# Window keys of the second sample group queued behind the last page tile on the Sync queue

## The chip, the core and the metric

The kernel runs on one core of one Trainium2 chip. Its metric is the device time in microseconds of one execution; several runs are taken and their median is given. One execution was also recorded by the hardware profiler, and all rows below are from that recording, with times counted from the start of its span.

## What is computed

The reference is one inference step of a decoder trunk of two layers (DEPTH is 2), for a prompt of 256 tokens and for eight samples of four new tokens each, which carry a cache of 1024 past positions. Every layer does, for both:

```
z = einsum(x, w_in) + b_in                    # queries, keys, values, gates
y_nsa = nsa_mixer(...)                        # compressed, selected and window attention over paged keys
y_dil = dilated_mixer(...)                    # three dilated windows
x = layer_norm(ALPHA * x + mixed @ w_o)
x = layer_norm(ALPHA * x + square(relu(x @ w_ff1)) @ w_ff2)
```

The change touches the loads of the first mixer's sample part. That part reads, per sample, eight pages of 128 positions (compressed keys and values, selected keys and values), and 512 rows of window keys and values that lie apart from the pages in `cache_nsa_win`.

## The kernel before

The program is one hand-ordered stream for each engine; semaphores join them. SyncE (SP) and GpSimd (POOL) issue most loads, each from its own queue, in the order in which they stand in the code; an instruction that waits holds back all that stands behind it on its engine.

The eight samples are worked on as two groups of four. Each group has 16 page tiles, so that tiles 0 to 15 belong to the first group and tiles 16 to 31 to the second. A page tile is two pages of one sample, in 128 partitions; it comes as two loads of 192 KB. `load_tile(t)` stands on both issuing engines: SP's returns at once for odd `t` (line 603), POOL's for even `t` (line 886), so that SP loads the even tiles and POOL the odd ones. There are eight slots for page tiles (four in `pages`, two in `qd`, two in `yT`), and a slot is free when the tile eight earlier has been used: SP waits at lines 612 and 614 for `kst` and `rg` of tile t-8. Tile 30 goes to the slot in `yT` that tile 22 had. Tile 32 is no cache page: it is the prompt's own keys and values, written to the output earlier and read back by SP at line 769.

For every tile, `second_tile(t)` on TensorE (PE) first transposes the selected keys (two transposes, `kst`), then the compressed ones (four transposes of `regrouped`, `cmpt`), which ScalarE's (ACT) `regroup(t)` at line 1023 has copied out of the slot. ACT and VectorE (DVE) copy the results out of PSUM (`keep_keys`, line 1033, and `keep_cmp`, line 1459).

For the second group, PE does tiles 24 to 31 in one row, then the four transposes of tile 32, then `window_keys(0..3)`: 16 transposes of the window keys of its four samples, which lie in `kv_ring[1]`. These are the four loads of 256 KB that `load_kv(3)` issues at line 643. It waits at line 634 until the attention values of the first sample of the first group are used up (`dn_pv`), since these were in the same buffer. After the window keys come the window scores and then `compress`, the matmuls of the compression network.

In SP's queue, `load_kv(3)` stands between tile 28 and tile 30 (tile 29 and tile 31 are POOL's). Behind them stand tile 32's load at line 769, and then `gate_unit(0)`, which waits for `compress`. POOL's queue goes on, after tile 31, with the values of the second group (`load_kv(4)`, line 907: eight loads of 64 KB and one of 256 KB).

Of the kernel before, what the change touches and what calls it, by code (L numbers as in the profile page):

```python
# [250 lines left out]
def build(nc, x_prompt, x_sample, cache_nsa_kv, cache_nsa_win, cache_dil_w128, cache_dil_w512, cache_dil_w2048,  # L251
# [11 lines left out]
    with ExitStack() as ctx:  # L263
# [288 lines left out]
        def _(sp):  # L552
# [41 lines left out]
            for l in range(layers):  # L594
                ld = bass.ds(l, 1)

                def page(b, m):
                    v = sp.value_load(ptab[0:1, 8 * b + m:8 * b + m + 1], min_val=0, max_val=n_pool - 1)
                    return flat[bass.ds(l * n_pool + v, 1)]

                def load_tile(t):

                    if t % 2 != 0:
                        return
                    s = t % PG_SLOTS
                    if t < 2:
                        sp.wait_ge(dd_pv.sem, dd_pv.after(l, 0))
                        sp.sem_inc(sp_steps, 1)
                    if t in (4, 5):
                        sp.wait_ge(mg_mm.sem, mg_mm.after(l, 0))  # L610
                        sp.sem_inc(sp_steps, 1)
                    sp.wait_ge(kst.sem, kst.after(l, t - 7))
                    sp.sem_inc(sp_steps, 1)
                    sp.wait_ge(rg.sem, rg.after(l, max(t - 7, 0)))
                    sp.sem_inc(sp_steps, 1)
                    b, m = 4 * (t // 16) + t % 4, t % 16 // 4
                    for h in range(2):
                        sp.dma_start(pg_slot[s][64 * h:64 * h + 64], page(b, 2 * m + h)[:, :, 0:3].rearrange(  # L618
                            "o (q s) c h d -> (o q) s (c h d)", s=2)).then_inc(pg_rdy[s].sem, 16)
# [36 lines left out]
                def load_kv(k):  # L656
                    kv_free(k)
                    buf = kvring[:, k % 2]
                    if k < 6 and k % 3 == 0:
                        for i in range(4):  # L660
                            kv_dma(k, buf[:, 512 * i:512 * i + 512].rearrange("p (m f) -> p m f", m=4),
                                   cache_nsa_win[ld, 4 * (k // 3) + i, :, 0].rearrange("o (m p) h d -> p (o m) (h d)", p=128))
                    elif k < 8:
                        sp.wait_ge(s_toep.sem, 16)
                        kv_dma(k, toep_nsa[k - 6].rearrange("p (h n) -> p h n", h=4),
                               bass.AP(toep_dram.tensor, 127 + 4 * (k - 6) * 128 * 384, [[383, 128], [128 * 384, 4], [1, 256]]))
                    elif k < 10:
                        for i in range(2):
                            kv_dma(k, buf[:, 768 * i:768 * i + 768].rearrange("p (h n) -> p h n", h=3),
                                   bass.AP(toep_dram.tensor, 127 + (8 + 2 * (k - 8) + i) * 128 * 384, [[383, 128], [4 * 128 * 384, 3], [1, 256]]))  # L670
                    else:
                        load_branches(k - 10, kv_rdy[k % 2])
# [81 lines left out]
                    sp.sem_inc(sp_steps, 1)  # L754
                    load_dil(b, 1, dil_v[b], dv_rdy[b])

                for t in range(24, 29):
                    load_tile(t)
                load_kv(3)
                for t in range(29, 32):  # L760
                    load_tile(t)

                sp.wait_ge(kvp_out.sem, kvp_out.after(l, 16))
                sp.sem_inc(sp_steps, 1)
# [220 lines left out]
        def _(act):  # L985
# [13 lines left out]
            for l in range(layers):  # L999
# [118 lines left out]
                for g in range(2):  # L1118
# [8 lines left out]
                    if g == 0:  # L1127
                        act.wait_ge(tm_ev.sem, tm_ev.after(l, 18))

                        def out_rows(dst, src):  # L1130
                            act.dma_start(dst, src).then_inc(tm_out.sem, 16)

                        out_rows(kv_sample[ld].rearrange("o b t c h d -> (o b t) (c h d)"), tm[0:ND, 2, 0:512])
                        out_rows(win_prompt[ld, 0].rearrange("o (t p) c h d -> p (o t) (c h d)", p=128), tm[:, 0:2, 512:768])
                        out_rows(win_sample[ld, :, WIN - DT:WIN].rearrange("o b t c h d -> (o b) t (c h d)"), tm[0:ND, 2, 512:768])
                        for dg, (w, _) in enumerate(DIL):
                            a = 768 + 512 * dg
                            rows = dil_prompt[dg].shape[2]
                            src = tm[:, 1:2, a:a + 512] if rows == 128 else tm[:, 0:2, a:a + 512]
                            out_rows(dil_prompt[dg][ld, 0].rearrange("o (t p) c h d -> p (o t) (c h d)", p=128), src)  # L1140
                            rows = dil_sample[dg].shape[2]
                            out_rows(dil_sample[dg][ld, :, rows - DT:rows].rearrange("o b t c h d -> (o b) t (c h d)"), tm[0:ND, 2, a:a + 512])

                        roll(cache_dil_w128, d128_sample, slice(0, DB))
# [222 lines left out]
            def squares_before(i):  # L1367

                _, n, b = ROW_TILES[i]
                v = selw[0:n, i]  # L1370
                A.activation(y_rows[i][:, 0:512], bank(b, 0, 512, 0, n), ACT.Square, bias=v[:, 2:3], accum_out=v[:, 4:5])
                A.activation(y_rows[i][:, 512:896], bank(b + 1, 0, 384, 0, n), ACT.Square, bias=v[:, 2:3], accum_out=v[:, 5:6]).then_inc(row_q.sem, 1)

            def squares_last(i):

                _, n, b = ROW_TILES[i]
                v = selw[0:n, i]
                A.activation(y_rows[i][:, 896:1024], bank(b + 1, 384, 128, 0, n), ACT.Square, bias=v[:, 2:3], accum_out=v[:, 6:7]).then_inc(row_q.sem, 1)
# [1424 lines left out]
```

## Time and profile before

| what | value |
|---|---|
| median of 3 runs | 1377.27 us (1375.34 to 1378.55) |
| the profiled execution | 1378.33 us |
| its span, first to last instruction | 1376.7 us |
| PE busy | 1303.3 us, 95% of the span |
| ACT, DVE and POOL busy | 347.5, 636.5 and 159.3 us |
| mean granted clock of PE | 0.990 |

The span is 1.6 us shorter than the time of its execution, and the profiled execution is 1.1 us above the median of the runs. Layer 0 has the stretch around the change at 205 to 232 us, layer 1 at 870 to 898 us.

### The profile page before, as it was taken

What the parts mean: (1) busy time and instruction counts of PE and PEld (TensorE: products, weight loads), DVE (VectorE), ACT (ScalarE), POOL (GpSimd) and SP (SyncE); (2) the same over time, 40 slices, a digit from 0 to 9 for tenths busy, and PEclk for the clock granted to TensorE, in tenths of its full rate; (3) what the DMA queues carried; (4) which work ended last, traced back from release to release, by engine and by line L of the source; (5) the groups of instructions that cost most, each with busy time, mean ns of one, the idle gap of its engine ahead of it and who ended that gap; (6) DMA issues with size and microseconds to landing.
All of it is one profiled execution on the core that took longest, in us unless ns stands there. A gap on an engine that the chain in (4) does not pass through costs nothing.

```text
span 1376.7 us, 26991 instructions
## 1 busy us (share of the span) xinstructions
PE 1303.3 (95%) x10506; PEld 1156.1 (84%) x10506; DVE 636.5 (46%) x1430; ACT 347.5 (25%) x988; POOL 159.3 (12%) x268
## 2 busy tenths in 40 slices
PE   7999878999999999999999998799999999999997
PEld 4799666777767999999989997577777699999997
DVE  2455244534423366654155534454444234765435
ACT  1234143343320222200033333523433012210001
POOL 1102334200000100000101124440000010000000
PEclk9999999999999999999999999999999999999999
DMA  9779955695676469974654786667857537789451
GB/s 273 206 216 251 235 155 129 198 308 197 197 254 215 123 214 303 305 278 153 186 158 134 207 222 199 171 193 234 279 175 225 195 135 237 259 287 337 155 183 36
DMA packets 213275, 289.75 MB, mean 210 GB/s; under 512 B 14282, under 2 KB 201884, under 8 KB 211868
## 3 DMA queue, kind: packets, MB, share of 16 engines
q1 hardware_dynamic: 193813, 190.64, 47.2%
q10 hardware_dynamic: 9287, 72.18, 13.8%
q0 software_dynamic: 10048, 25.19, 7.2%
q8 instruction: 84, 1.38, 0.4%
q14 instruction: 43, 0.35, 0.1%
HBM read 278.07 MB, written 72.49 MB: 255 GB/s over the span
## 4 chain that ended last, share of the span: by engine, by line
PE 88%; DVE 4%; DMA 2%; ACT 2%; issue 2%; SPq 2%; DVEq 0%; ACTq 0%
PE psum L2012 80%; PE psum L2016 9%; DMA yT<-in_cache_nsa_kv 1%; DMA kv_ring<-in_cache_nsa_win 1%; SPq L643 1%; SPq L618 1%; DVE pt L1744 1%; DMA arena<-in_x_sample 0%; DVE logit L1635 0%; ACT arena L1098 0%; DVE logit L1800 0%; DVE logit L1616 0%; ACT pt L1156 0%; DVE arena L1822 0%; ACT logit L1233 0%
## 5 line engine op out<-in xcount | busy, mean ns | idle before, releaser
L2012 PE MATMUL psum<-arena,w_ring 128*128 128x144 f32 (+4 forms) x3040 | 415.3, 295 | 1.7 <-DVE arena L1824 1.7
L2012 PEld LDWEIGHTS psum<-arena,w_ring 128*128 128x128 f32 x3040 | 395.3, 190 | 14.7 <-issue 3.4
L2012 PE MATMUL psum<-xT,w_ring 128*128 128x288 f32 (+1 forms) x1120 | 237.3, 361 | 3.9 <-ACT kt L1265 3.1
L2012 PEld LDWEIGHTS psum<-xT,w_ring 128*128 128x128 f32 x1120 | 181.1, 191 | 40.6 <-issue 6.9
L2012 PE MATMUL psum<-arena 128*128 128x144 f32 (+4 forms) x1114 | 157.6, 302 | 0.1
L2012 PEld LDWEIGHTS psum<-arena 128*128 128x128 f32 (+2 forms) x1114 | 135.6, 189 | 9.5 <-issue 7.4
L2012 PE MATMUL psum<-pt,w_ring 128*128 128x144 f32 (+2 forms) x432 | 67.5, 298 | 1.5 <-ACT logit L1083 1.1
L2012 PEld LDWEIGHTS psum<-pt,w_ring 128*128 128x128 f32 x432 | 58.1, 190 | 8.8 <-ACT logit L1083 4.7
L1477 DVE TENSOR_TENSOR arena<-w_ring 128x512 f32<-128x512 f32 x48 | 33.2, 692 | 67.6 <-PE psum L2012 59.7
L970 POOL TENSOR_TENSOR arena<-arena 128x144 f32<-128x144 f32 x24 | 11.7, 489 | 421.4 <-DVE arena L1859 420.1
L1744 DVE COPY pt<-psum 128x512 f32<-128x512 f32 x28 | 19.4, 692 | 85.1 <-PE psum L2016 85.1
L2016 PE MATMUL psum<-ident,regrouped 128*128 128x128 f32 x364 | 56.3, 286 | 2.1 <-ACT regrouped L1023 1.7
L1459 DVE COPY arena<-psum 128x512 f32<-128x512 f32 x58 | 39.8, 688 | 38.0 <-PE psum L2016 37.6
L2016 PEld LDWEIGHTS psum<-ident,regrouped 128*128 128x128 f32 x364 | 44.9, 148 | 7.5 <-issue 3.3
L1480 DVE TENSOR_TENSOR w_ring<-w_ring 128x512 f32<-128x512 f32 x70 | 47.9, 684 | 0.0
L2012 PE MATMUL psum<-pt,arena 128*64 128x128 f32 (+1 forms) x432 | 42.5, 281 | 4.0 <-DVE pt L1744 3.1
L2012 PEld LDWEIGHTS psum<-pt,arena 128*64 128x64 f32 (+1 forms) x432 | 35.1, 148 | 11.2 <-DVE pt L1744 8.0
L2016 PE MATMUL psum<-ident,arena 128*128 128x128 f32 (+3 forms) x222 | 37.1, 287 | 7.8 <-DMA arena<-in_x_sample 7.3
L907 POOL DMA_DIRECT2D w_ring<-in_cache_nsa_kv x64 | 38.4, 600 | 40.6 <-issue 40.6
L1362 ACT COPY arena<-psum 128x144 f32<-128x144 f32 x6 | 1.7, 280 | 163.0 <-PE psum L2012 163.0
L907 POOL DMA_DIRECT2D kv_ring<-in_cache_nsa_kv x64 | 38.1, 596 | 37.2 <-issue 37.2
L2016 PE MATMUL psum<-ident,logit 128*128 128x128 f32 (+2 forms) x210 | 33.5, 293 | 9.4 <-DVE logit L1666 7.5
(353 smaller groups left out, 1778.3 us busy)
## 6 DMA issues: line engine op xcount, KB each, us to landing
w_ring<-in_w_ff SPq DMA_DIRECT2D x64, 1024.0 KB, 6.0
w_ring<-in_w_in SPq DMA_DIRECT2D x44, 1024.0 KB, 6.3
out<-in_cache_dil_w ACTq DMA_DIRECT2D x8, 1984.0 KB
w_ring<-in_w_o SPq DMA_DIRECT2D x8, 1024.0 KB, 7.2
out<-in_cache_nsa_win ACTq DMA_DIRECT2D x8, 992.0 KB
pages<-in_cache_nsa_kv POOLq DMA_DIRECT2D x32, 192.0 KB, 4.6
pages<-in_cache_nsa_kv SPq DMA_DIRECT2D x32, 192.0 KB, 5.1
arena<-in_cache_dil_w SPq DMA_DIRECT2D x46, 128.0 KB, 5.0
```

The lines of the kernel that those rows point to most:

```text
L618: sp.dma_start(pg_slot[s][64 * h:64 * h + 64], page(b, 2 * m + h)[:, :, 0:3].rearrange("o (q s) c h d -> (o q) s (c h d)", s=2)).then_inc( ...
L643: sp.dma_start(dst, src).then_inc(kv_rdy[k % 2].sem, 16)
L907: pool.dma_start(buf[64 * (m % 2):64 * (m % 2) + 64, 256 * (m // 2):256 * (m // 2) + 256].rearrange("p (s f) -> p s f", s=2), page(b, m)[: ...
L970: P.tensor_tensor(relu[:, 0, half(t)], res[:, 0, half(t)] if c == 1 else relu[:, 0, half(t)], res[:, c, half(t)], ALU.add).then_inc(added. ...
L1362: A.copy(p1_kept, bank(bank_set(q)[0], 0, HALF)).then_inc(p1_ev.sem, 1)
L1459: V.tensor_copy(cmp_cols(t), bank(b).rearrange("p (f n h j) -> p f j h n", f=4, n=8, h=2)).then_inc(t_ev.sem, 1)
L1477: V.tensor_tensor(s1, a21, a22, ALU.add).then_inc(dlink.sem, 1)
L1480: V.tensor_tensor(a21, a11, a21, ALU.subtract)
L1744: V.tensor_copy(pt[:, 6 * (u % 2):6 * (u % 2) + n, :].rearrange("p a b -> p (a b)"), bank(0, 0, 128 * n)).then_inc(pt_d.sem, 1)
L2012: return T.matmul(out, w, x, start=start, stop=stop, **kw)
L2016: return T.transpose(out, in_, ident[0:n, 0:n])
```

## The change

In SP's queue the loop over the last page tiles now runs to 32 in one piece, and `load_kv(3)` stands behind it. Since SP issues only the even tiles, one tile changes its place with the keys: tile 30's two loads, with their waits, now stand ahead of the four loads of the window keys. The same instructions are issued, in both layers. POOL's queue and all other engines are not touched.

```
-                for t in range(24, 29):
+                for t in range(24, 32):
                     load_tile(t)
                 load_kv(3)
-                for t in range(29, 32):
-                    load_tile(t)
 
                 sp.wait_ge(kvp_out.sem, kvp_out.after(l, 16))
                 sp.sem_inc(sp_steps, 1)
```

## Rows read from the trace of the kernel before

**Rows 1.** The page, its chain that ended last: shares by engine.

```profile
PE 88%; DVE 4%; DMA 2%; ACT 2%; issue 2%; SPq 2%; DVEq 0%; ACTq 0%
```

**Rows 2.** The chain in order of time, layer 0: start us, us, what.

```profile
212.07 0.02 SPq L613
...
212.93 0.55 SPq L618
...
214.24 6.65 DMA yT<-in_cache_nsa_kv
```

**Rows 3.** Timeline of layer 0: start us, us, engine, line, operation [idle before].

```profile
209.85 0.44 PE L2016 MATMUL psum<-ident,yT 128*128 128x128 f32 x2
...
209.99 2.03 SPq L643 DMA_DIRECT2D kv_ring<-in_cache_nsa_win  x4
...
210.23 0.62 ACT L1023 COPY regrouped<-yT 128x512 f32<-128x512 f32 x1
...
210.99 0.63 PE L2016 MATMUL psum<-ident,regrouped 128*128 128x128 f32 x4
...
211.49 0.44 PE L2016 MATMUL psum<-ident,pages 128*128 128x128 f32 x2
...
213.59 0.60 POOL L901 DMA_DIRECT2D yT<-in_cache_nsa_kv  x1 [0.55 <-issue]
...
215.03 0.58 SPq L769 DMA_DIRECT2D pages<-out  x1
...
221.02 0.41 PE L2016 MATMUL psum<-ident,yT 128*128 128x128 f32 x2 [2.99 <-DMA yT<-in_cache_nsa_kv]
...
222.85 0.62 ACT L1023 COPY regrouped<-pages 128x512 f32<-128x512 f32 x1 [0.24 <-PE psum L2016]
...
224.68 0.72 PE L2016 MATMUL psum<-ident,kv_ring 128*128 128x128 f32 x4
```

**Rows 4.** Timeline of layer 1, the same places.

```profile
880.92 0.58 SPq L769 DMA_DIRECT2D pages<-out  x1
...
887.10 0.66 PE L2016 MATMUL psum<-ident,yT 128*128 128x128 f32 x2 [3.20 <-DMA yT<-in_cache_nsa_kv]
...
888.93 0.62 ACT L1023 COPY regrouped<-pages 128x512 f32<-128x512 f32 x1 [0.24 <-PE psum L2016]
...
890.65 0.60 PE L2016 MATMUL psum<-ident,kv_ring 128*128 128x128 f32 x4
...
894.31 0.62 PE L2012 MATMUL psum<-kt,qn 128*32 128x512 f32 x2 [1.03 <-DVE pt L1553]
```

**Rows 5.** DMA issues in short stretches of layer 0: KB each, us to landing.

```profile
qd<-in_cache_nsa_kv SPq DMA_DIRECT2D x1, 192.0 KB, 3.1
kv_ring<-in_cache_nsa_win SPq DMA_DIRECT2D x1, 256.0 KB, 5.6
yT<-in_cache_nsa_kv POOLq DMA_DIRECT2D x1, 192.0 KB, 6.7
pages<-out SPq DMA_DIRECT2D x2, 256.0 KB, 7.0
```

**Rows 6.** Busy time by stretch; the last three columns are clock, DMA share, GB/s.

```profile
216.00:217.00 1.00, 1.00 (x13) 0.57 (x12) 0.90 (x2) 0.68 (x2) 0.60 (x1) 1.00 1.12 183
...
159.00:162.40 3.40, 3.38 (x19) 2.26 (x20) 0.00 (x0) 0.79 (x2) 1.73 (x4) 0.50 0.95 220
...
221.60:224.90 3.30, 3.23 (x16) 3.26 (x17) 1.38 (x2) 1.92 (x5) 1.96 (x3) 0.50 0.20 63
...
890.60:895.30 4.70, 3.67 (x34) 2.04 (x32) 2.23 (x4) 1.09 (x2) 2.42 (x4) 1.00 0.36 98
```

**Rows 7.** Timeline of PE, layer 0, window keys of the first group.

```profile
159.02 1.09 PE L2016 MATMUL psum<-ident,kv_ring 128*128 128x128 f32 x4 [5.67 <-DMA kv_ring<-in_cache_nsa_win]
...
164.62 0.62 PE L2012 MATMUL psum<-kt,qn 128*32 128x512 f32 x2 [0.88 <-DVE pt L1553]
```

**Rows 8.** SP's own waits, 200 to 262 us: us in total, times, longest.

```profile
SPq L721 <- PE psum L2012: 33.3, 2, 25.2
```

## The prediction

> **What bounds the kernel now.** The page's chain that ended last comes first: PE holds 88% of it and DMA 2% [rows 1]. So nearly every microsecond by which PE starts a step later or earlier reaches the end, and a load counts only where PE stands still for it. The chain in order of time has one such place near the change in each layer: in layer 0 it runs through SP's issue and ends in a load of `yT` that starts at 214.24 and takes 6.65 us, so that it lands at 220.89 [rows 2]. This is the second half of tile 30. The timeline shows the price: PE is idle for 2.99 us ahead of tile 30's transposes in layer 0 and for 3.20 us in layer 1 [rows 3, 4].
>
> Why the load is slow is read from the stretches. At 216 to 217 us the DMA engines are busy throughout and move only 183 GB/s [rows 6]. The same kind of load in a quiet stretch (tile 28 into `qd`, by SP) lands 3.1 us after its issue [rows 5]. Tile 30 queues behind the four window-key loads, 1 MB, issued from 209.99 [rows 3], and shares the engines with POOL's tile 31.
>
> The clock is the third thing to read. After the wait, the granted clock is 0.50 (1.2 GHz in place of 2.4) from 221.6 to 224.9 us [rows 6], while PE works through tiles 30 to 32.
>
> **The change step by step.** It removes and adds no instruction. On SP, tile 30 goes ahead of the keys.
>
> *Tile 30, earlier.* It has to wait for tile 22's transposes, which end at 209.85 + 0.44 = 210.29 [rows 3]. From the first wait of `load_tile(30)` to its first load SP needs 212.93 - 212.07 = 0.86 us, and the second load follows 1.31 us later (214.24 - 212.93) [rows 2]. So the loads are issued at 211.15 and 212.46 in place of 212.93 and 214.24: 1.78 us earlier. With nothing ahead of them I take the quiet landing, 3.1 us [rows 5]: 215.6. PE is free for tile 30 at 221.02 - 2.99 = 218.03 [rows 3], so even a landing of 5 us would be hidden. The wait for tile 30 goes away; its worth is 2.99 and 3.20 us if nothing else is late.
>
> *The keys, later.* SP starts with them at about 212.46 + 0.55 + 0.1 = 213.1 in place of 209.99, and needs 2.03 us to issue them [rows 3]. Their last quarter landed 5.6 us after issue [rows 5]. Issued at about 214.6, it would land at 220.2 by the same duration, and at 221.6 by the 7.0 us of the worst load in the stretch [rows 5]. PE starts the window keys at 224.68 now [rows 3]. So the keys themselves are hidden.
>
> *Tile 31 is POOL's* and is issued when it was. Its second load landed at 213.59 + 6.7 = 220.3 [rows 3, 5], only 0.6 us ahead of tile 30; with tile 30 out of its way it now shares with the keys. PE wants it about one tile after 218.03: a tile takes about 0.93 us where nothing is waited for, so near 219.0.
>
> *Tile 32, what is late next.* Its load at line 769 stands behind both in SP's queue, before as after. It was issued at 215.03 and landed 7.0 us later, at 222.03; in layer 1 at 880.92 + 7.0 = 887.92 [rows 3 to 5]. Nobody noticed, since ACT came to it only at 222.85 and 888.93. With tile 30's wait gone, PE is through tile 31 by about 220.3, ACT is ready for tile 32 well before 222, and **the wait moves to tile 32**. How far does its landing move? SP issues the same run of instructions, begun at 210.29 in place of 209.99: 0.3 us later. The DMA engines get their first byte later too, since the first load of the burst is issued at 211.15 in place of 209.99, 1.16 us. The burst is the same bytes, so its end moves by 0.3 to 1.16 us if it drains as it did. I take the middle, 0.73. The outer bounds: if both delays add, 1.46 us; downwards, if the crowding of the two page tiles goes away altogether, tile 32 lands as a quiet load does, 3.1 us after 215.33, at 218.4, ahead of all need.
>
> *The path behind tile 32.* From `regroup` to its transposes is 210.99 - 210.23 = 0.76 us, and the next work on PE starts 211.49 - 210.99 = 0.50 later [rows 3]: 1.26 us at full clock. So the window keys start at 222.03 + 0.73 + 0.03 + 1.26 = 224.05, against 224.68: 0.63 us gained in layer 0. In layer 1 it is 887.92 + 0.73 + 0.03 + 1.26 = 889.94 against 890.65 [rows 4]: 0.71. Together 1.34 us, not the 6.2 us of both waits.
>
> *The clock, moved with the wait.* PE now stands still from about 220.3 to 222.76 + 0.03 + 0.76 = 223.55, about 3.2 us, as long as before, but later. If the half clock follows again, it falls on the window keys and the scores behind them. Their price at either level is in the trace: the same stage of the first group took 164.62 - 159.02 = 5.60 us with the clock at 0.50 for most of it [rows 6, 7], and 894.31 - 890.65 = 3.66 us at full clock [rows 4, 6]. That is 1.94 us per layer at most, nothing at least; between ends so far apart, and with a wait that is split by the two tiles, I take half: 0.97 per layer, 1.94 for both.
>
> *Behind line 769* SP comes to `gate_unit(0)`, where it waits 25.2 us [rows 8]. This hides the shift of SP by 0.3 us; without that cover it would cost 0.3.
>
> **The sum.** -1.34 + 1.94 = +0.6 us. On the profiled execution that is 1378.33 + 0.6 = 1378.9; on the median of the runs, 1377.27 + 0.6, it is **1377.9 us**.
>
> The Trainium skill, page "DMA: Bandwidth & Descriptors", section "Anatomy of one DMA — SWDGE (gpsimd) path", gives a fitted time for one DMA of that path: about 2.0 us and the bytes over 436 GB/s. Taken for tile 32's 256 KB it would be an estimate of 2.6 us, a landing at 217.9 and no wait at all, as in the first rival below. The trace disagrees: the same load took 7.0 us in both layers [rows 5].
>
> **The rivals.**
>
> *The wait goes away and none takes its place.* If tile 32 lands before PE needs it, PE goes from 218.03 through two tiles of 0.93 us and tile 32's 0.76 to the window keys at about 220.7: 4.0 us gained in layer 0, as much in layer 1, since the half clock's share in these tiles goes too. That is -8.0 us: 1369.3. For it speaks that the mixture of two page tiles moved only 183 GB/s [rows 6], so that pulling tile 30 out of it gives the engines time back. Against it: 1 MB of keys now stands between tile 30 and tile 32 with less of a head start. A part of it, tile 32 landing 0.8 us earlier than now, would be worth 1.34 / 2 + 0.73 + 0.8 = 2.2 us per layer with no half clock behind it: -4.4, 1372.9. Chance of gains beyond 2.75 us: 0.17.
>
> *The half clock lands on the window keys in both layers.* This is the other side. The place is the stage from window keys to scores, the price 1.94 us each: -1.34 + 3.88 = +2.5 us, and with tile 32 at its outer 1.46 us the gain of 1.34 turns into a loss of about 0.1, so +4.0: 1381.3. It decides from where tile 32 lands 0.85 us later than now or more. For it: both waits of about 3 us were followed by the half clock [rows 6]. Against it: part of the stage is DVE's and ACT's copying, which hides some. Chance of a loss beyond 2.75 us: 0.19.
>
> *Tile 31 takes the place of tile 30.* It landed at 220.3; should the keys crowd it as much, PE waits about 1.3 us for it, from 219.0. This changes nothing at the end, as tile 32 is later still. It is a part of the forecast.
>
> **How the numbers follow.** About 0.2% (2.75 us) is what a measurement of this kernel can tell from no change. The forecast, the wait moved on to tile 32 and the end about where it was, gets 0.64. The gain beyond gets 0.17, the loss beyond 0.19. The range goes down to the partial gain, 1373.5, and up to near the outer loss, 1381.0; the likeliest case alone spans 1375.3 (no half clock, and tile 32 landing 0.3 us earlier than taken in both layers: -1.34 - 0.6) to 1380.0, where the 0.2% ends.
>
> **What the changed profile would show.** Tile 30's two loads issued near 211.2 and 212.5 and landed by 216; no idle of PE ahead of its transposes; the keys' loads from about 213.1; ACT idle ahead of `regroup` of tile 32, released by the DMA of `pages<-out`, with a landing of 222.3 to 223.5; window keys of layer 0 at 223.5 to 224.7; a half-clock stretch that begins behind 222. The prediction is wrong if PE has no wait of 2 us or more between tiles 29 and the window keys (then it is faster), if the keys themselves release PE, or if tile 31 lands behind tile 32.

## The result and the profile after

The changed kernel takes **1383.2 us** (median of 5 runs, 1382.68 to 1384.82), against 1377.27 before: a ratio of 1.0041 with a 95% interval of 1.0026 to 1.0057, so **5.9 us slower**. The forecast was 1377.9 with a range up to 1381.0. Its profiled execution took 1383.2 us too, with a span of 1381.5 us, 4.8 us more than before.

The chain by engine shows nothing of this. Its whole per cents are those of [rows 1], PE at 88%, DMA and SP's queue at 2% each:

```profile
PE 88%; DVE 4%; DMA 2%; SPq 2%; ACT 2%; issue 2%; ACTq 0%; DVEq 0%
```

So the stretch has to be read piece by piece, the chain in order of time first (start us, us, what). Layer 0 of the kernel after answers to [rows 2], and the last two rows are layer 1:

```profile
209.17 0.54 SPq L618
...
210.46 0.54 SPq L618
...
211.12 0.53 SPq L643
...
211.69 2.34 SPq L643
...
215.40 7.02 DMA pages<-out
...
878.49 0.54 SPq L618
...
882.88 8.91 DMA pages<-out
```

Before, the chain went through a load of `yT`, tile 30. Now it goes through the load of `pages`, tile 32: the wait has moved to where the prediction said. One size is new: the second key load's issue held SP for 2.34 us in layer 0, where the others took about 0.5. Tile 32 took 7.02 us to land in layer 0, as long as before, though it was issued 2.35 us later, and 8.91 in layer 1, where it was issued only 0.5 later.

The timeline of layer 0 answers to [rows 3] (start us, us, engine, line, operation, in brackets the idle time before and its releaser; line numbers behind the edit are smaller by 2):

```profile
207.87 0.44 PE L2014 MATMUL psum<-ident,yT 128*128 128x128 f32 x2
...
216.31 0.41 PE L2014 MATMUL psum<-ident,yT 128*128 128x128 f32 x2 [0.27 <-DMA yT<-in_cache_nsa_kv]
...
218.25 0.41 PE L2014 MATMUL psum<-ident,yT 128*128 128x128 f32 x2 [0.66 <-DMA yT<-in_cache_nsa_kv]
...
222.44 0.62 ACT L1021 COPY regrouped<-pages 128x512 f32<-128x512 f32 x1 [3.40 <-DMA pages<-out]
...
223.20 1.08 PE L2014 MATMUL psum<-ident,regrouped 128*128 128x128 f32 x4 [3.30 <-ACT regrouped L1021]
...
224.08 1.06 PE L2014 MATMUL psum<-ident,kv_ring 128*128 128x128 f32 x4
...
229.78 0.62 PE L2010 MATMUL psum<-kt,qn 128*32 128x512 f32 x2 [0.88 <-DVE pt L1551]
```

PE waits 0.27 us for tile 30 where it waited 2.99, then 0.66 for tile 31, then 3.30 for tile 32. The same in layer 1, which answers to [rows 4]:

```profile
877.17 0.44 PE L2014 MATMUL psum<-ident,yT 128*128 128x128 f32 x2
...
891.81 0.62 ACT L1021 COPY regrouped<-pages 128x512 f32<-128x512 f32 x1 [4.03 <-DMA pages<-out]
...
892.58 1.09 PE L2014 MATMUL psum<-ident,regrouped 128*128 128x128 f32 x4 [4.30 <-ACT regrouped L1021]
...
893.46 1.06 PE L2014 MATMUL psum<-ident,kv_ring 128*128 128x128 f32 x4
...
899.16 0.62 PE L2010 MATMUL psum<-kt,qn 128*32 128x512 f32 x2 [0.88 <-DVE pt L1551]
```

To compare, count from the start of tile 22's transposes, which nothing in the change touches. Before, they start at 209.85 [rows 3] and in layer 1 at 875.72, and layer 0's scores at 228.47:

```profile
228.47 0.62 PE L2012 MATMUL psum<-kt,qn 128*32 128x512 f32 x2 [1.03 <-DVE pt L1553]
...
875.72 0.44 PE L2016 MATMUL psum<-ident,yT 128*128 128x128 f32 x2
```

| from tile 22, layer 0 / 1 | before | after | later by |
|---|---|---|---|
| tile 32 landed | +12.18 / +12.20 | +14.55 / +14.62 | 2.37 / 2.42 |
| window keys start | +14.83 / +14.93 | +16.21 / +16.29 | 1.38 / 1.36 |
| window scores start | +18.62 / +18.59 | +21.91 / +21.99 | 3.29 / 3.40 |

The stage from keys to scores took 3.79 and 3.66 us before; it now takes 5.70 in both layers. Both layers together are 6.69 us late. The span shows 4.8 of it, because this execution came to layer 0's stretch 1.98 us sooner (207.87 against 209.85), ahead of any changed transfer.

Why tile 32 lands later is read from what the transfers moved. Stretches of layer 0, the kernel before and then the kernel after, from +2 to +5 us behind tile 22's start and from there to tile 32's landing (busy us of PE, PEld, DVE, ACT, POOL; then granted clock, DMA share, GB/s). The row behind each pair is the queue of SP's loads from +0 to +5 (packets, MB, share of the engines):

```profile
211.85:214.85 3.00, 2.70 (x25) 1.86 (x25) 1.88 (x3) 2.33 (x7) 1.20 (x2) 1.00 1.11 317
214.85:222.03 7.18, 3.95 (x33) 2.64 (x31) 2.77 (x4) 3.35 (x9) 3.59 (x6) 0.96 0.91 190
q1 hardware_dynamic: 2053, 1.02, 70.6%
...
209.87:212.87 3.00, 2.72 (x25) 1.88 (x25) 1.88 (x3) 2.33 (x7) 1.20 (x2) 1.00 0.64 130
212.87:222.42 9.55, 5.62 (x40) 3.49 (x38) 4.15 (x6) 4.03 (x10) 5.33 (x9) 0.82 0.97 230
q1 hardware_dynamic: 163, 0.23, 20.4%
```

Before, the four key loads lead the burst. SP issues them about 0.5 us apart, and at 317 GB/s 1.02 of SP's 1.70 MB have moved by +5. After, tile 30's two loads lead: they are 192 KB each, SP issues them 1.29 us apart, and the keys follow from +3.25. So 0.23 MB have moved by +5 (layer 1: 0.92 before, 0.26 after). From there on the transfers were not slower than before, 230 GB/s against 190; SP's queue had 0.8 MB more left.

The clock explains the longer stage. Stretches of the kernel after, with the same columns:

```profile
224.00:229.70 5.70, 4.91 (x26) 3.36 (x24) 2.08 (x3) 1.17 (x2) 2.99 (x5) 0.54 0.26 86
229.70:233.00 3.30, 3.22 (x18) 2.02 (x19) 2.10 (x2) 0.00 (x0) 2.16 (x4) 1.00 0.24 65
```

Behind the wait, the level is the lower one (1.2 GHz) for almost all of the stage, in layer 1 as well (0.58 from 893.46 to 899.16); before, the same stage of layer 1 had 1.00 [rows 6].

### The profile page after: what moved, and what is told of

Read it like the earlier page. It is cut to its first block, busy times and chain, and to the rows that moved or that the text cites. A ratio compares the mean times of both kernels' runs of the same rounds, so it can differ in the third digit from the quotient of the medians.

```text
span 1381.5 us, 26991 instructions
## 1 busy us (share of the span) xinstructions
PE 1305.5 (94%) x10506; PEld 1156.0 (84%) x10506; DVE 637.1 (46%) x1430; ACT 347.4 (25%) x988; POOL 158.9 (12%) x268
## 3 DMA queue, kind: packets, MB, share of 16 engines
q8 instruction: 84, 1.38, 0.4%
## 4 chain that ended last, share of the span: by engine, by line
PE 88%; DVE 4%; DMA 2%; SPq 2%; ACT 2%; issue 2%; ACTq 0%; DVEq 0%
PE psum L2010 80%; PE psum L2014 9%; DMA pages<-out 1%; SPq L643 1%; SPq L618 1%; DVE pt L1742 1%; DMA kv_ring<-in_cache_nsa_win 0%; DMA arena<-in_x_sample 0%; DVE logit L1633 0%; ACT arena L1096 0%; SPq L586 0%; DVE logit L1614 0%; ACT pt L1154 0%; DVE arena L1820 0%; DVE pt L1551 0%
## 5 line engine op out<-in xcount | busy, mean ns | idle before, releaser
L968 POOL TENSOR_TENSOR arena<-arena 128x144 f32<-128x144 f32 x24 | 11.7, 487 | 428.1 <-DVE arena L1857 427.0
L2014 PEld LDWEIGHTS psum<-ident,regrouped 128*128 128x128 f32 x364 | 43.3, 145 | 16.5 <-issue 11.9
```

The lines of the kernel that those rows point to most:

```text
L968: P.tensor_tensor(relu[:, 0, half(t)], res[:, 0, half(t)] if c == 1 else relu[:, 0, half(t)], res[:, c, half(t)], ALU.add).then_inc(added. ...
L2014: return T.transpose(out, in_, ident[0:n, 0:n])
```

## The experiments

Theory W (wait and clock): tile 32 lands late because the bytes of the keys stand ahead of it in SP's queue, PE starts the window keys later, and the half clock behind the wait makes their stage longer. Rivals stand with each run. "The kernel after" is the changed kernel, and a time is compared with runs of the kernel before on the same chip (1377.8 to 1378.4 us there). The code is cut: waits, counters and arguments that go with an edit are left out.

**A. Tile 32 ahead of the keys, behind tile 30.**

```
                 for t in range(24, 32):
                     load_tile(t)
-                load_kv(3)
...
                 sp.dma_start(pg_slot[0][:, :, 0:256], kv_prompt[...]).then_inc(pg_rdy[0].sem, 16)
+                load_kv(3)
```

> The changed kernel with tile 32's load also ahead of the window keys on SP (tiles 24 to 31, tile 32, keys). Theory W (the loss is the wait for tile 32, the last load behind the keys, and the half clock that follows it): the keys are now the last load of the burst, they need no copy and no extra transposes before PE can use them, so PE goes on about 2 us earlier per layer than in the changed kernel, and the shorter wait may also spare the half clock on the window keys (1.9 us): 4 to 8 us off 1383.2, so 1375 to 1379. Rival D (whatever is last in this burst lands about as late and is followed by the same slow stage; the order does not matter): 1382 to 1384.

1381.55 us, ratio 1.0021 (1.0009 to 1.0033): between W's range and D's. The ratio is 0.2% under that of the kernel after, though the two intervals overlap. The wait for tile 32 was gone and PE waited for the keys in its place, 2.36 and 3.37 us, with the half clock behind it again (stage 5.21 and 5.28):

```profile
891.96 1.05 PE L2014 MATMUL psum<-ident,kv_ring 128*128 128x128 f32 x4 [3.37 <-DMA kv_ring<-in_cache_nsa_win]
```

The new order only put another load of the burst in the place of the one that is waited for.

**B. Matmuls that serve nothing in the wait** (the kernel after with five more).

```
                     if g:
+                        for _ in range(5):
+                            mm(bank(7, 0, TOK), ident[:, :], zf[:, QD, :])
                         pe.wait_ge(t_ev.sem, t_ev.after(l, 31))
                         transposed_cmp(32, 0)
```

> The changed kernel with five extra matmuls of 288 columns on PE (about 2.4 us, results not used) between tile 31 and tile 32, where PE waits 3.3 to 4.3 us. Theory W: the landing of tile 32 stays, but the granted clock stays at 1.0 in the stage of the window keys, which then takes about 3.7 us in place of 5.6 to 5.7: 1.9 us less per layer, 1379.4. Rival C (the stage is slow for another reason, or the clock falls in any case): 1383 or, as the extra matmuls cost time, a little more.

1383.28 us, ratio 1.0037 (1.0024 to 1.0050). The stage went back to 3.66 us in both layers, so the half clock was its price, as W says; but the time is rival C's, the end did not move. This profile has PE idle on "issue" for 1.28 us in the midst of layer 0's dilated scores, and for 1.84 us near the same place in layer 1:

```profile
395.07 0.38 PE L2010 MATMUL psum<-arena,qd 128*32 128x32 f32 x6 [1.28 <-issue]
```

**C. Half the key bytes** (the kernel after with two of the four loads; PE transposes two samples' keys twice, and the other two samples' keys are left out).

```
-                        for i in range(4):
+                        for i in range(2 if k == 3 else 4):
                             kv_dma(k, ...)
```

> The changed kernel with only two of the four window-key loads of the second group (0.5 MB in place of 1 MB); PE transposes the keys of the first two samples twice, so the keys of the other two are left out of the computation. Theory W: the bytes of the keys ahead of tile 32 hold it back; with half of them it lands about 2 to 3 us earlier in both layers, the wait shrinks from 3.4 and 4.0 us to 1.5 us or less, and the half clock with it: 1375 to 1379. Rival P (POOL's loads and the later issue hold tile 32 back, not the keys): it lands less than 0.7 us earlier, 1382 or more.

1375.91 us, ratio 0.9986 (0.9976 to 0.9997). Tile 32 was copied 2.9 us sooner than in the kernel after (+11.7 and +11.65 against +14.57 and +14.64), as W says. PE's waits for it shrank to 1.29 and 1.63 us, but the half clock went in layer 1 alone: the stage took 5.71 us in layer 0, behind the shorter wait, and 3.67 in layer 1.

**E. Tile 32 early, into idle columns of the logits' buffer** (all work done; the keys stand last).

```
                 load_tile(28)
+                sp.wait_ge(dn_pt.sem, dn_pt.after(l, 1))
+                sp.dma_start(logit[:, 128:640]..., kv_prompt[...]).then_inc(t32_rdy.sem, 16)
                 load_tile(30)
                 load_kv(3)
```

> The changed kernel with tile 32 loaded ahead of tile 30, into a part of logit that is free by then, so that it is no longer behind the keys. Theory W: nothing waits for tile 32; PE waits for the keys alone, which landed about 13.6 us after tile 22's transposes in the changed kernel, against 16.2 for the start of the window keys: 2.6 us less per layer, and 1.9 more where the half clock goes with it: 1374 to 1378. Rival D: the keys land as late as tile 32 did, 1381 to 1383.

1377.2 us, ratio 0.9994 (0.9981 to 1.0007): 6 us faster than after, no different from before. With 256 KB out of the burst, the keys start at +12.65 and +12.78, behind waits of 1.57 and 2.03 us for their own loads. The stage took 5.10 us in layer 0 and 3.72 in layer 1, with the clock at 1.00 from 886.9 to 890.6.

**F. Three of the four key loads early, into the same idle columns.**

```
                 load_tile(28)
+                sp.wait_ge(dn_pt.sem, dn_pt.after(l, 1))
+                for i in range(3):
+                    sp.dma_start(logit[:, 128 + 512 * i:640 + 512 * i]..., cache_nsa_win[ld, 4 + i, :, 0]...)
                 load_tile(30)
-                load_kv(3)                    # four loads
+                load_kv(3)                    # the fourth load alone
```

> Three of the second group's four key loads are issued behind tile 28, ahead of tile 30, into columns of the logits' buffer that nothing uses from the first group's last transposes to the second group's sums; the fourth goes behind tile 30 into its old buffer, tile 32 behind it. If bytes of the keys in the queue are what holds back tile 30 (order before) or tile 32 (order after), both waits of TensorE shrink to below 0.7 us, the window keys start at +11 to +12.7 us behind the transposes of tile 22 (before +14.8, after +16.2), and 1368 to 1373 us result. Rival: the megabyte costs the same wherever it stands, since it only moves the delay to tile 30 again: tile 30 lands as late as in the order before, window keys at +14.5 to +15, 1376 to 1379 us.

**1371.27 us, ratio 0.9954 (0.9939 to 0.9969): faster than both kernels.** The keys start at +11.57 and +11.47, the scores at +15.24 and +15.13. PE waits for tile 32 by 1.15 us in layer 0, more than the 0.7 expected, and the clock stays up in both layers:

```profile
220.85 0.63 PE L2021 MATMUL psum<-ident,regrouped 128*128 128x128 f32 x4 [1.15 <-ACT regrouped L1028]
```

```profile
221.00:225.00 4.00, 2.97 (x32) 2.18 (x32) 1.98 (x3) 1.09 (x2) 2.52 (x5) 1.00 0.21 65
880.00:888.00 8.00, 6.04 (x54) 4.27 (x52) 4.42 (x7) 3.98 (x9) 4.58 (x8) 1.00 0.46 108
```

The megabyte does not cost the same wherever it stands: its first three quarters are issued from 204.38 on, 5.36 us ahead of tile 22, where PE waits for no load.

**G. GpSimd holds its values** (the kernel after).

```
-                    elif k in (2, 5):
+                    elif k in (2, 4, 5):
                         pool.wait_ge(wint.sem, wint.after(l, 4 * (k // 3) + 4))
```

> The changed order, but GpSimd's queue holds its value loads of the second group (those behind tile 31) until the window keys are transposed. If these loads share the blame for the late landing of tile 32, it lands about 5 us behind its issue and TensorE's window keys start at +14 to +15 us (after +16.2); if SP's key loads alone hold it, tile 32 still takes 7 us or more and the keys start at +16 us or later. The values come later, so the time at the end may be longer than 1383 us in either case, and the stage is what tells.

1383.01 us, ratio 1.0041 (1.0027 to 1.0056). Neither side in full. Tile 32 was copied at +13.69 and +13.22, 0.9 and 1.4 us sooner than in the kernel after, and the keys started at +15.33 and +14.86; but it still took 7.5 us from its issue (883.69 to 891.21 in layer 1). Holding GpSimd's values back takes about 1 us off the landing; the rest stays with SP's own loads in front of tile 32.

```profile
883.69 0.59 SPq L767 DMA_DIRECT2D pages<-out  x1
...
891.21 0.62 ACT L1021 COPY regrouped<-pages 128x512 f32<-128x512 f32 x1 [2.84 <-DMA pages<-out]
```

**H. The fill with fewer instructions**: B with three matmuls of 480 columns.

```
-                        for _ in range(5):
-                            mm(bank(7, 0, TOK), ident[:, :], zf[:, QD, :])
+                        for _ in range(3):
+                            mm(bank(7, 0, 480), ident[:, :], zf[:, QD:QD + 2, :]...[:, 0:480])
```

> The changed order with three matmuls of 480 columns that serve nothing between tile 31 and tile 32 (as many columns as the five of 288 columns, two instructions fewer). If the half clock behind the wait is worth its full price at the end, the stage from window keys to window scores takes 3.7 us in both layers and the time is 1379 to 1380.5 us; the gap in the dilated scores that the five showed would have to be gone or to lie in a covered place. Rival: the stage is shorter but what follows it waits for something else, so that 1382.5 to 1384 us remain without any such gap.

1383.53 us, ratio 1.0045 (1.0032 to 1.0058). Scores at +19.33 and +19.50, 2.6 and 2.5 us sooner than in the kernel after, and again nothing at the end. Where it was given back is seen in part: 1.16 us of "issue" ahead of 393.06, and in layer 1 a half-clock stretch at 954.5 behind a wait of 2.20 us for ACT, where the kernel after waits 1.53 and keeps its clock:

```profile
953.31 5.81 PE L2010 MATMUL psum<-xT,w_ring 128*128 128x288 f32 x16 [2.20 <-ACT kt L1263]
```

```profile
893.00:896.80 3.80, 2.77 (x27) 1.98 (x26) 1.98 (x3) 1.09 (x2) 1.81 (x3) 1.00 0.29 95
954.50:958.00 3.50, 3.50 (x10) 2.42 (x9) 0.13 (x2) 2.08 (x8) 0.00 (x0) 0.53 1.43 575
```

**J. Existing work into the wait** (the kernel after; no instruction added).

```
                     if g:
+                        page_scores(1, 3)
+                    window_keys(0)
+                    window_keys(1)
+                    if g:
                         transposed_cmp(32, 0)
-                    window_keys(0)
-                    page_scores(g, 3)
-                    window_keys(1)
                     window_keys(2)
```

The first group keeps its order; on ACT the copy of tile 31's keys goes ahead of tile 32's.

> The changed order of transfers; on TensorE the last page scores and the first two window keys of the second group stand ahead of tile 32's transposes (on ScalarE the copy of tile 31's keys stands ahead of tile 32's regroup), so that about 1.9 us of work that exists anyway lies in the wait for tile 32, and no instruction is added. If the wait for tile 32 and the half clock behind it are what costs the 5.9 us, the window scores start at about +20 us behind the transposes of tile 22 (after +21.9) and the time is 1379 to 1381 us. Rival: what follows the scores is bound elsewhere, so that an earlier stage brings nothing at the end: scores earlier, time 1382.5 to 1384 us.

1385.51 us, ratio 1.0045 (1.0030 to 1.0061): both sides wrong on the time. The scores came at +19.65 and +20.01, about 2 us sooner, as W said. But PE still waited, 0.71 us for the keys in layer 0, 2.30 for the keys and 0.64 for tile 32 in layer 1, and the clock stayed at the lower level past the scores, through `compress`, which in the kernel after has 1.00:

```profile
220.30:228.50 8.20, 5.87 (x30) 4.02 (x28) 2.77 (x4) 1.59 (x3) 4.64 (x8) 0.51 0.47 124
228.50:234.00 5.50, 5.46 (x16) 2.98 (x17) 3.46 (x3) 0.00 (x0) 3.32 (x6) 0.50 0.23 63
```

**K. Two keys ahead of tile 32, two behind** (all work done).

```
+                for i in range(2):
+                    sp.dma_start(kvring[:, 1, 512 * i:512 * i + 512]..., cache_nsa_win[ld, 4 + i, :, 0]...)
                 sp.dma_start(pg_slot[0][:, :, 0:256], kv_prompt[...]).then_inc(pg_rdy[0].sem, 16)
+                load_kv(3)                    # the other two
```

> The changed order, but only two of the four key loads (512 KB) stand ahead of tile 32 in SP's queue, the other two behind it; all work is done. If the bytes ahead of tile 32 hold it back, TensorE waits 1 to 2 us less for it than in the kernel after, the window keys start at +13 to +14.5 us (after +16.2), and with a possible wait for the last two keys 1375 to 1379 us result. Rival: what holds tile 32 back is its place as the last transfer of a batch that all engines share, whatever stands ahead: keys at +15.5 to +16.3 us, 1381.5 to 1384 us.

1378.55 us, ratio 0.9995 (0.9982 to 1.0007), as W expected: keys at +13.27 and +13.98, no wait for tile 32 in layer 0 and 2.25 us in layer 1. The stage still took 4.39 and 5.60 us.

All runs together. The shift of the scores against before (both layers summed) is from the profiled execution, and so is the shift of PE's last instruction, counted from tile 22 of layer 0, so that it holds all that is lost or gained behind the scores too. The last column is the change of the time (the ratio and its interval, times 1377.3 us):

| kernel | scores later by | PE's last instruction later by | end later by |
|---|---|---|---|
| after | +6.69 | +6.8 | +5.6 (3.6 to 7.9) |
| A tile 32 ahead of the keys | +2.02 | +4.2 | +2.9 (1.2 to 4.5) |
| C half the key bytes | -1.60 | -1.7 | -1.9 (-3.3 to -0.4) |
| E tile 32 early | -2.96 | -2.1 | -0.8 (-2.6 to +1.0) |
| F three keys early | -6.84 | -6.2 | -6.3 (-8.4 to -4.3) |
| K split keys | +0.03 | +2.7 | -0.7 (-2.5 to +1.0) |
| B five fills | +2.65 | +6.3 | +5.1 (3.3 to 6.9) |
| H three fills | +1.62 | +6.0 | +6.2 (4.4 to 8.0) |
| G values held | +3.42 | +4.1 | +5.6 (3.7 to 7.7) |
| J work into the wait | +2.45 | +10.7 | +6.2 (4.1 to 8.4) |

In the six kernels that only move or leave out transfers of SP, the start of the scores tells the end: five lie inside the interval, E 0.4 us outside. G lies 0.3 us below its interval. In the kernel after nothing behind the scores takes the loss back, and hardly anything adds to it. The profiled executions of B, J and K took 2 to 3 us longer than the median of their runs, which the columns from the profile hold and the last one does not.

In J, B and H something behind the scores costs again, in the executions that were profiled. J loses 2.7 and 2.4 us in `compress`, at the lower clock, and 3.2 us more from 398.2 on, behind an idle time of 2.07 us on "issue". B's two idle times on "issue" are most of its 3.6 us. H's 4.3 us are its idle time ahead of 393.06 and 2.3 us at 953.31, with a smaller loss between. But A and K, which add no instruction, lose 2.2 us each at the same kind of place as H at 953.31: K in layer 1 too, A at 284.96 in layer 0, behind waits for ACT of 2.04 and 2.29 us. These are the kernel before, K, and K's clock (0.59):

```profile
950.14 4.15 PE L2012 MATMUL psum<-xT,w_ring 128*128 128x288 f32 x16 [1.53 <-ACT kt L1265]
...
951.75 5.81 PE L2014 MATMUL psum<-xT,w_ring 128*128 128x288 f32 x16 [2.04 <-ACT kt L1267]
...
951.75:955.95 4.20, 4.20 (x11) 3.04 (x12) 1.48 (x9) 2.08 (x8) 0.00 (x0) 0.59 1.64 628
```

## Why the prediction was wrong

- **Tile 30, tile 31, the keys: right.** The wait for tile 30 fell from 2.99 to 0.27 us. Its second load landed 5.7 us after its issue (estimated: 3.1), at 216.2, which PE did not feel beyond 0.27 us. Tile 31 cost 0.66. The keys released PE nowhere in the kernel after.
- **The wait moves to tile 32: right**, and this was the likeliest case. PE waits 3.30 us and in layer 1 4.30 for it.
- **Its landing: the step that failed.** "How far does its landing move?" was answered by 0.73 us, with 1.46 as the outer bound; it moved by 2.37 and 2.42. The prediction held that the burst is the same bytes and let it drain as it did, moved only by its start. The start did move as taken: the first load goes out at +1.30 (209.17 - 207.87) in place of +0.14, 1.16 us later. But the drain became longer as well, 14.55 - 1.30 = 13.25 us against 12.18 - 0.14 = 12.04. So a gain of 0.67 us per layer became a loss of 1.37. That bytes ahead set the landing is shown by C, E, F and K; that GpSimd's values have a part in the drain, by G, where layer 1's fell to 13.22 - 1.31 = 11.9 us. Why the same bytes need longer in this order is read from the two traces alone, and no run tests it by itself: the big key loads no longer lead, so that by +5 SP's queue had moved 0.23 MB in place of 1.02, and the rest, though at 230 GB/s in place of 190, ended later. SP's blocked issue in layer 0 isn't it: layer 1 had no such block, issued tile 32 at +5.71 in place of +7.53, and saw it land at the same place.
- **The clock: the second mis-sized term.** Its place and its full price were right (1.94 taken from the first group; 5.70 - 3.79 = 1.91 and 5.70 - 3.66 = 2.04 measured), but the sum took half. It came in full in both layers, and at 223.20 it also slowed tile 32's own transposes, so that from ACT's copy to the keys 1.64 us passed (224.08 - 222.44) in place of 1.26. The rival with the half clock in both layers named this and set its decision point at a landing 0.85 us later; at 2.4 its loss was larger than its outer 4.0.
- **The sum with measured sizes**, layer 0: landing 2.37 - 0.73 = 1.64 more than taken, the path behind it 0.37, the clock 1.91 - 0.97 = 0.94, and the forecast's own +0.34 (0.97 - 0.63): 3.29, as in the table.
- **How much of the 5.9 us is the clock's.** Of the 6.69 us in the profiled execution, 2.74 stand ahead of the window keys (1.38 + 1.36) and 3.95 in the stage behind them (1.91 + 2.04), which B and H bring back to 3.66 us by keeping the clock up. That such a loss reaches the end is shown by the kernel after, where PE's last instruction is as late as the scores, and by J, whose losses in `compress` stay to the end too. B and H did not bring the end down: their profiled executions lost the gain again at the places named above. Whether the fills cause this is open. F, without any, has 1.25 us of "issue" near the same scores in layer 0, and A and K have H's slow stretch without any.
- SP's shift hid behind `gate_unit(0)` as said, in spite of the 2.34 us: SP's longest wait there is 26.0 us in place of 25.2.
- The fit that the prediction sets against tile 32's 7.0 us is one for GpSimd's loads. Tile 32 is SP's and stood behind 1 MB, so its 7.0 us say nothing against the fit. The lower end of the range, 1373.5, is not the partial gain that it is said to be: that was 1372.9. Nothing hangs on it.

The Trainium skill, page "DMA: Bandwidth & Descriptors", section "Queues, rings and completion order", says that SP has one ring on each DMA engine, and that each DMA engine takes the transfers of such a ring in order. The trace agrees: tile 32 was copied at +14.6 with four key loads ahead of it and at +11.7 with two.

The Trainium skill, page "TensorE: Matmul & The Clock Gate", section "HAM oscillation — how this bites in real kernels", tells of a kernel in which a wait for a transfer between short runs of matmuls made each next run start at the lower clock. The trace agrees: 0.54 and 0.58 in the stage behind the wait for tile 32. It was not so behind every wait here: in E's layer 1, 2.03 us of waiting for the keys were followed by 1.00.

## What to carry to other kernels

Where a burst of loads in one queue ends later than the engine needs it, a new order of it gained nothing here (A, K and the change itself): it chose which load is waited for. What paid was to start bytes of it earlier, into memory that is idle just then (F, three loads, 6.3 us faster; E, one load, no clear gain). For a wait that moves, ask what work comes behind it, and put the full price of the lower clock on that work into the range: it came in both layers here, and in one of two in C and E. When a burst is re-ordered, ask what its first loads move and how fast they are issued, and measure where its end goes: here its start moved by 1.2 us and its end by 2.4.

## What the runs showed of the hardware

- One of four like issues of 256 KB on SP took 2.34 us where the others took 0.5; tile 32's load, issued behind it, landed no later than in layer 1, where no issue took so long (+14.55 and +14.62).
- Four loads of 256 KB, issued about 0.5 us apart with little else in flight, moved at 317 GB/s; with two loads of 192 KB, issued 1.29 us apart, in front of them it was 130 GB/s over the same three microseconds.
- In J, with work spread through the wait, the lower clock stood from 220.3 to 234.0 us (0.51 and 0.50); in the kernel after from 219.0 to 229.7 (0.50, then 0.54).
- The length of the last wait did not tell whether the lower clock follows: 1.29 us in C's layer 0 were followed by 0.53, 2.03 us in E's layer 1 by 1.00.
- Three to five more matmuls, 170 us ahead, came with an idle time of PE on "issue" of 1.2 to 1.3 us in the midst of 96 small matmuls in layer 0. At a later instruction the kernel before has 0.15 us, the kernel after 0.43, F 1.25 and J 2.07, without added matmuls.
